# First-stage weights in three pieces, partly issued by ScalarE, with a second set of TensorE fillers

### What is the reference?

```python
fq, fk, fv, ff, dq, dk, dv, iq, ik, iw = jnp.split(x @ w_in, points, axis=-1)
# then: forgetting attention on fq, fk, fv, ff; an indexer (iq, ik, iw) that picks the top 256 keys,
# gathered attention on dq, dk, dv; output projection; layer norm; SwiGLU; layer norm
```

### What was edited?

The weights of the first stage come in three pieces: chunk 0, chunks 1 and 2, chunks 3 to 7. ScalarE issues the first piece; SyncE starts with x chunk 0, and then issues piece 2, x chunks 1 and 2, piece 3 and the other chunks. Within a piece the order is now `dk`, `dv`, `ik`/`ff`, for the transfers and for both parts. The constants' matmuls become 12 at the start and 4 more once the first low weights are there.

```diff
--- before.py
+++ after.py
@@ -69,10 +69,11 @@
 STORES = [(0, 2), (2, 4), (4, KD)]
 PARTS = 4
 RING = 3
-WARM_UP = 10
+WARM_UP = 12
+WARM_AGAIN = 4
 KEEP_WARM = (3, 8)
 UNSCALED = 3
-PIECES = [slice(0, 2), slice(2, KD)]
+PIECES = [slice(0, 1), slice(1, 3), slice(3, KD)]
 X_STEPS = KD + 1
 XR = 7
 VALUES = ["fv0", "fv1", "fv2", "fv3"]
@@ -281,7 +282,7 @@
 
 
         w_loaded = [sem(f"w_loaded{s}") for s in range(RING_2)]
-        ikff_loaded, w_dk_loaded, w_dv_loaded = ([sem(f"{name}_loaded{s}") for s in range(2)] for name in ("ikff", "w_dk", "w_dv"))
+        ikff_loaded, w_dk_loaded, w_dv_loaded = ([sem(f"{name}_loaded{s}") for s in range(len(PIECES))] for name in ("ikff", "w_dk", "w_dv"))
         first_hi_done, first_lo_done, query_loaded = sem("first_hi_done"), sem("first_lo_done"), [sem(f"query_loaded{s}") for s in range(2)]
         x_first_loaded = [sem(f"x_first_loaded{c}") for c in range(2)]
         x_loaded = [sem(f"x_loaded{s}") for s in range(XR)]
@@ -435,9 +436,9 @@
 
             def load_first(part):
                 ks = PIECES[part]
-                sp.dma_start(w_ikff[:, ks, :], d["w_ikff"][:, ks, :]).then_inc(ikff_loaded[part], 16)
                 sp.dma_start(w_dk[:, ks, :], d["w_in"][UNITS.index("dk") - 1][:, ks, :]).then_inc(w_dk_loaded[part], 16)
                 sp.dma_start(w_dv[:, ks, :], d["w_in"][UNITS.index("dv") - 1][:, ks, :]).then_inc(w_dv_loaded[part], 16)
+                sp.dma_start(w_ikff[:, ks, :], d["w_ikff"][:, ks, :]).then_inc(ikff_loaded[part], 16)
 
             def load_x(k):
                 if k >= XR:
@@ -453,12 +454,13 @@
                 sp.dma_start(d["fvT"][v * P:(v + 1) * P, :], vT[v % 2][:, :]).then_inc(v_stored[v % 2], 16)
 
 
-            load_first(0)
             for n, rows in enumerate(HALVES):
                 sp.dma_start(x_raw[0][:, rows], x_chunks[0][:, rows]).then_inc(x_first_loaded[n], 16)
+            load_first(1)
             load_x(1)
-            load_first(1)
-            for k in range(2, KD):
+            load_x(2)
+            load_first(2)
+            for k in range(3, KD):
                 load_x(k)
             load("fk0")
             for n, table in enumerate(("key_cos", "key_sin")):
@@ -568,12 +570,12 @@
 
             def first_high(part):
                 ks = PIECES[part]
-                act.wait_ge(ikff_loaded[part], 16)
-                nc.scalar.copy(first_hi[:, ks, R_IK:R_DV], w_ikff[:, ks, :]).then_inc(first_hi_done, 1)
                 act.wait_ge(w_dk_loaded[part], 16)
                 nc.scalar.copy(first_hi[:, ks, R_DK:R_IK], w_dk[:, ks, :]).then_inc(first_hi_done, 1)
                 act.wait_ge(w_dv_loaded[part], 16)
                 nc.scalar.copy(first_hi[:, ks, R_DV:ROWS_N], w_dv[:, ks, :]).then_inc(first_hi_done, 1)
+                act.wait_ge(ikff_loaded[part], 16)
+                nc.scalar.copy(first_hi[:, ks, R_IK:R_DV], w_ikff[:, ks, :]).then_inc(first_hi_done, 1)
 
             def x_high(k):
                 if k == 0:
@@ -655,11 +657,16 @@
                 nc.scalar.copy(vT[0][:, cols], pp[:, 6 + part % 2, 0:n]).then_inc(dv_out, 1)
 
             gates = slice(HD, HD + HEADS)
+            act.dma_start(w_dk[:, PIECES[0], :], d["w_in"][UNITS.index("dk") - 1][:, PIECES[0], :]).then_inc(w_dk_loaded[0], 16)
+            act.dma_start(w_dv[:, PIECES[0], :], d["w_in"][UNITS.index("dv") - 1][:, PIECES[0], :]).then_inc(w_dv_loaded[0], 16)
+            act.dma_start(w_ikff[:, PIECES[0], :], d["w_ikff"][:, PIECES[0], :]).then_inc(ikff_loaded[0], 16)
             first_high(0)
             x_high(0)
+            first_high(1)
             x_high(1)
-            first_high(1)
-            for k in range(2, KD):
+            x_high(2)
+            first_high(2)
+            for k in range(3, KD):
                 x_high(k)
             split_high(0)
             for b in range(0, KB, 2):
@@ -931,7 +938,13 @@
                     mm = nc.tensor.matmul(out, x[:, k, first_rows(b)], w[:, k, :], start=k == 0 and part == 0, stop=k == KD - 1 and part == 2)
                 return mm
 
+            def fill(times):
+                for _ in range(times):
+                    nc.tensor.matmul(pp[:, 7, 0:P], mean_of[:, :], mean_of[:, :], start=True, stop=True)
+
             def first_stage():
+                pe.wait_ge(first_lo_done, 3)
+                fill(WARM_AGAIN)
                 pe.wait_ge(first_hi_done, 3)
                 for b in range(KB):
                     if b % (KB // 2) == 0:
@@ -947,6 +960,8 @@
                     pe.wait_ge(x_lo_done, k + 2)
                     if k == PIECES[1].start:
                         pe.wait_ge(first_lo_done, 6)
+                    if k == PIECES[2].start:
+                        pe.wait_ge(first_lo_done, 9)
                     for b in range(KB):
                         mm = first_product(k, b, range(3))
                         if k == KD - 1:
@@ -1045,8 +1060,7 @@
 
 
             pe.wait_ge(zeroed, 1)
-            for _ in range(WARM_UP):
-                nc.tensor.matmul(pp[:, 7, 0:P], mean_of[:, :], mean_of[:, :], start=True, stop=True)
+            fill(WARM_UP)
             first_stage()
             queries("iq0")
             queries("iq1")
@@ -1376,7 +1390,7 @@
 
             def first_low(part):
                 ks = PIECES[part]
-                for n, (raw, cols) in enumerate(((w_ikff, slice(R_IK, R_DV)), (w_dk, slice(R_DK, R_IK)), (w_dv, slice(R_DV, ROWS_N)))):
+                for n, (raw, cols) in enumerate(((w_dk, slice(R_DK, R_IK)), (w_dv, slice(R_DV, ROWS_N)), (w_ikff, slice(R_IK, R_DV)))):
                     dve.wait_ge(first_hi_done, 3 * part + n + 1)
                     nc.vector.tensor_tensor(first_lo[:, ks, cols], raw[:, ks, :], f32(first_hi[:, ks, cols]), ALU.subtract).then_inc(first_lo_done, 1)
 
@@ -1391,9 +1405,11 @@
 
             first_low(0)
             x_low(0)
+            first_low(1)
             x_low(1)
-            first_low(1)
-            for k in range(2, KD):
+            x_low(2)
+            first_low(2)
+            for k in range(3, KD):
                 x_low(k)
             dve.wait_ge(angles_loaded, 32)
             for q in range(P // 32):
```

### What did one profiled run look like?

One profiled execution on the slowest core, in us unless ns is written; L12 is line 12 of the kernel. 1 busy time (PEld: TensorE's weight loads), 2 busy tenths in 40 slices (PEclk: granted clock), 3 DMA queues, 4 the chain that ended last, 5 costly groups with the idle time before them and its releaser, 6 DMA issues.

```text
span 388.1 us, 7294 instructions; the slowest of 8 cores (383.7 to 388.1 us)
## 1 busy us (share of the span) xinstructions
PE 371.1 (96%) x2957; PEld 341.9 (88%) x2957; DVE 202.7 (52%) x653; ACT 111.5 (29%) x211; POOL 28.4 (7%) x36
## 2 busy tenths in 40 slices
PE   4999999999999999998899999999999999999993
PEld 4999866899999999976676769999999999999992
DVE  1672460799999999995766674355000000001106
ACT  2651133661223114325545544024000000200003
POOL 0000320227232000000000000000000000000000
PEclk9999999999999999998999999999999999999998
DMA  6998132370163123499300970899999998880001
GB/s 155 326 322 177 43 96 38 141 199 28 58 220 109 44 71 127 166 332 290 115 2 6 315 251 31 257 291 344 333 339 303 318 372 280 276 281 27 2 0 56
DMA packets 20448, 69.27 MB, mean 179 GB/s; under 512 B 3320, under 2 KB 4216, under 8 KB 20160
## 3 DMA queue, kind: packets, MB, share of 16 engines
q1 hardware_dynamic: 20384, 68.75, 55.2%
q10 hardware_dynamic: 32, 0.07, 0.1%
HBM read 62.44 MB, written 6.37 MB: 177 GB/s over the span
## 4 chain that ended last, share of the span: by engine, by line
PE 65%; DVE 29%; issue 2%; DMA 2%; ACT 1%; SPq 0%; DVEq 0%
PE pp L1277 34%; DVE rank L1495 10%; PE pp L931 9%; PE pp L1167 4%; PE pp L1205 3%; PE pp L1118 3%; DVE cand L1514 3%; DVE place_sample L1498 2%; DMA x_raw<-in_xT 2%; DVE spare_sample L1504 1%; PE pp L972 1%; DVE gate L1487 1%; DVE flip L1508 1%; PE pp L1010 1%; DVE turn_sample L1501 1%
## 5 line engine op out<-in xcount | busy, mean ns | idle before, releaser
L916 PE MATMUL pp<-x_hi,w_hi 128*128 128x352 f32 x192 | 63.5, 331 | 0.0
L918 PE MATMUL pp<-x_hi,w_lo 128*128 128x352 f32 x192 | 61.8, 322 | 0.0
L917 PE MATMUL pp<-x_lo,w_hi 128*128 128x352 f32 x192 | 61.6, 321 | 0.0
L1277 PE MATMUL pp<-hT,w 128*128 128x132 f32 x512 | 58.1, 276 | 0.0
L1277 PEld LDWEIGHTS pp<-hT,w 128*128 128x128 f32 x512 | 57.8, 190 | 0.0
L1495 DVE TENSOR_SCALAR_CACHE_REDUCE rank<-score,cand 128x1024 f32<-128x1024 f32 x33 | 42.1, 1274 | 0.0
L916 PEld LDWEIGHTS pp<-x_hi,w_hi 128*128 128x128 f32 x192 | 36.0, 188 | 4.2 <-issue 3.9
L1830 DVE TENSOR_TENSOR acts<-silu,pp 128x132 f32<-128x132 f32 x19 | 5.6, 292 | 61.6 <-PE pp L1277 61.6
L917 PEld LDWEIGHTS pp<-x_lo,w_hi 128*128 128x128 f32 x192 | 36.2, 189 | 0.0
L918 PEld LDWEIGHTS pp<-x_hi,w_lo 128*128 128x128 f32 x192 | 36.0, 188 | 0.0
L1277 PE MATMUL pp<-acts,w 128*128 128x132 f32 x308 | 35.0, 276 | 0.0
(11 more groups left out here) (259 smaller groups left out, 582.2 us busy)
## 6 DMA issues: line engine op xcount, KB each, us to landing
w<-in_w_late SPq DMA_DIRECT2D x43, 512.0 KB, 11.7
w_raw<-in_w_in SPq DMA_DIRECT2D x16, 512.0 KB, 4.6
w<-in_w_down SPq DMA_DIRECT2D x14, 512.0 KB, 5.5
w_raw<-in_w_late SPq DMA_DIRECT2D x9, 512.0 KB, 10.0
x_raw<-in_xT SPq DMA_DIRECT2D x7, 528.0 KB, 11.8
w<-in_w_down SPq DMA_DIRECT2D x7, 384.0 KB, 5.0
out_fkT<-fox_kT SPq DMA_DIRECT2D x4, 528.0 KB, 2.7
out_fvT<-vT SPq DMA_DIRECT2D x4, 528.0 KB, 3.9
```

What stands on the lines that cost most here:

```text
L916: nc.tensor.matmul(out, hi[:, k, :], x_hi[:, k, rows], start=k == 0, stop=False)
L917: nc.tensor.matmul(out, hi[:, k, :], x_lo[:, k, rows], start=False, stop=False)
L918: mm = nc.tensor.matmul(out, lo[:, k, :], x_hi[:, k, rows], start=False, stop=k == KD - 1)
L1277: mm = nc.tensor.matmul(out, w_2[slot_2(j)][:, k - k0, :], right_k, start=start and k == k0, stop=stop and k == k1 - 1)
```

### How fast was the old version?

| what | value |
|---|---|
| median of 3 runs | 389.43 us (388.35 to 389.68) |
| profiled execution, its own time | 389.85 us |
| span of its slowest core (core 4) | 388.1 us |
| spans of the 8 cores | 383.7 to 388.1 us |
| busy: TensorE matmul | 371.1 us (96%) |
| busy: VectorE | 202.7 us (52%) |
| busy: ScalarE | 111.5 us (29%) |
| chain that ended last | PE 65%, DVE 29%, issue 2%, DMA 2%, ACT 1% |

### Faster or slower?

Change in run time: +0.88%.

The changed kernel took 393.15 us in the median, the kernel before 389.56 us beside it: a ratio of 1.0088 (95% interval 1.0064 to 1.0113), so about 3.4 us slower. The profiled execution took 393.29 us; its slowest core, core 0, had a span of 391.5 us.

The account below looks back on a forecast made before the run. TensorE was taken to bound the kernel from its first product on. An earlier, denser first stage, capped by x's arrival at about 1.8 us, carried 1.7 to the end: 389.4 less 1.7 is 387.7 us, between 386.3 and 389.3.

Parts of the forecast that it names:

- What bounds the kernel: Whole kernel: TensorE bounds it from its first product on, staying on the chain of waits for 34.02 us.
- x chunk 0 is issued 1.38 us earlier: Start of first stage: x chunk 0, issued at 2.12 us behind three weight transfers, goes up to 1.38 us earlier.
- The second fillers remove most of the 1.55 us: First products: chunk 0's 24 took 5.16 us against 3.61 per 24 later; second fillers remove most of the 1.55 excess.
- The arrival of x chunk 1 caps the gain: Chunk 1's products: low part ready at 12.7 to 14.1, say 13.4 us, against a start at 15.24 before.
- the earlier issue: x chunk 1's arrival: earlier issue takes back 1.38 us at most, against 0.5 us for 164 KB more weights ahead.
- The later cap, on chunk 3: Chunk 3's products: wanted at 20.6 us, low part ready at 20.62; before, they started near 22.46.
- The other side: First stage: two queues share sixteen engines, first weights or chunk 1 arrive some 2 us later; about 390.5 us, slower 0.08.

### Why was the prediction wrong?

The prediction was 387.7 us, 1.7 us faster; the change was 3.4 us slower. **The main cause: the first weights, issued by ScalarE beside x instead of ahead of it, landed last, and the first product waits for them.** Their last cast began at 6.9 to 11.2 us instead of 4.0 to 7.5. With only that issue put back on SyncE's queue ahead of x, the kernel took 391.02 us, 1.0033 times the kernel before, where the whole change took 1.0088 times: 2.1 of its 3.4 us. With the second set of fillers (matmuls on a constant tile, run just ahead of the first product) taken out as well, it took 1.0005 times.

- *What bounds the kernel: TensorE from its first product on.* Held. The first stage of the slowest core ended 3.55 us later and its span was 3.4 us longer. Behind the first stage a core took 340.2 to 344.1 us in both kernels, by whether three scans on VectorE met a subtraction on GpSimd, and whether the clock then fell. With the scans moved three rounds later, clear of it, every core of both kernels took 340.2 to 340.5 us, and the changed kernel was still 2.85 us slower (389.47 against 386.62 us).
- *x chunk 0 is issued 1.38 us earlier, since the first weights leave by ScalarE's queue, and the first product moves with it.* This is the step that failed. x did land earlier, its first half at 4.9 us instead of 9.3. But the product needs both, and the sum let the weights arrive for nothing: on the slowest core their last 36 KB took 9.5 us, against 3.9 us on a core where they went ahead of x on one queue. Between 3 and 5 us the two queues finished packet for packet (88 against 96, then 72 against 71). The Trainium skill says this under "DMA: Bandwidth & Descriptors", section "Queues, rings and completion order": each transfer engine takes turns between the queue rows at packet granularity, and SyncE's and ScalarE's rows run on the same sixteen engines. The counts agree. The turns are not all of it: from 5 to 7 us both queues together moved under 100 GB/s, and with the queues swapped, x by ScalarE and weights by SyncE, the last weight was cast at 7.1 us in the mean instead of 9.2 (6.6 before) and the kernel took 391.15 us. How the delay divides among these is open.
- *The second fillers remove most of the 1.55 us that chunk 0's 24 products took longer than those of a later chunk.* Wrong. On the slowest core its 24 products took 5.33 us against 5.16. The fillers wait for the last low weights, by when TensorE had been idle for 5.2 us and its clock was at the lower level (0.50). They held up the first product by 1.4 us while x's high part was already being made. With them alone taken out the kernel took 391.1 us, 1.0041 times the kernel before instead of 1.0088, though the products of chunk 0 then took 0.8 us longer in the mean.
- *The arrival of x chunk 1 caps the gain: its low part is ready at 12.7 to 14.1 us.* The mechanism held, the term was mis-sized. With the first weights put back on SyncE's queue the first product came at 7.9 us in the mean with the second fillers and 8.0 without (9.3 before), but chunk 1's low part was ready only at 14.3 to 15.3 us without them (12.3 to 13.7 before), and its products began at 14.7 or 14.8, against 14.8 before. The prediction priced the 164 KB more of weights ahead of it at 316 GB/s, 0.5 us, a rate read where large packets moved; with them ahead of it, in small packets, the chunk landed 1.5 us later in the mean. And the earlier issue gave nothing back: even in the changed kernel x chunk 1 was issued at 3.07 us, as before. So without its two costs the change had nothing to give. The later cap, on chunk 3, held nothing up; its low part, forecast at 20.62 us as before, came at 21.4 to 21.9, on one core 0.1 us ahead of its products.
- *The other side: two queues share the sixteen engines, the weights arrive 2 us later, TensorE slows again, 390.5 us.* That is what happened, with a mean delay of the first product of 2.2 us and 4.5 on one core. The mechanism was right, its chance (0.08 for slower) too small and its 390.5 us 2.6 us too low. The metric is the slowest core, and the change widened the spread of the first products from 1.8 us to 4.6 us.

### What carries over to other kernels?

Here a second queue brought a share of turns and no more bandwidth (220 GB/s in the first 20 us of the slowest core, 244 before): small packets that everything waits for did better ahead of the bulk on one queue than beside it. Small packets ahead of a chunk of x also cost more than their bytes: price them at a rate measured on such packets. Before an operand is made to start earlier, ask what its consumer waits for besides it, and what stands ahead of the operand after next. Fillers that waited for the last input ran at the low clock and stood in the way; where they ended before the inputs were there, a later wait put the slow stretch under products that counted.

### What did the runs show of the hardware?

The length of one wait did not settle whether the clock fell. With the first weights early and the second fillers kept, chunk 0 ran at full clock, TensorE then waited up to 2.9 us for chunk 1, and the clock was at 0.50 from 16 to 20 us on one core. Without those fillers another core had the full clock there after a wait of 2.6 us, and none of the eight lost it there, with waits of up to 3.0 us. What decides it is not shown.

The record of the clock can miss a slow stretch. In the kernel before, the slowest core's record reads 1.00 throughout its first 24 us, yet its first 8 products took 2.52 us, as long as the 2.54 us of the changed kernel at 0.50, while 8 products of x's low part took 1.37 us in both. In the kernel before, core 4 (timeline, then busy by stage, the third number from the end is the granted clock):

```profile
10.08 2.52 PE L931 MATMUL pp<-first_hi,x_hi 128*128 128x328 f32 x8 [4.45 <-ACT x_hi L582]
...
14.03 1.37 PE L931 MATMUL pp<-first_hi,x_lo 128*128 128x328 f32 x8
```

```profile
10.00:12.00 2.00, 1.92 (x7) 1.95 (x8) 1.39 (x2) 1.41 (x2) 0.00 (x0) 1.00 1.01 330
```

The pace of the matmuls was the safer sign here.

A two-input scan on VectorE and a two-input subtraction on GpSimd ran one after the other: a scan of 8x32 elements took 2357 ns instead of 192 where the subtraction (2.4 us alone, 3.05 in the meeting) had come between, and on other cores it was the subtraction that waited (it then took up to 4.2 us). The Trainium skill, "SBUF — State Buffer", section "Who interferes with whom", says that a VectorE instruction with two SBUF inputs and a GpSimd instruction that reads SBUF exclude each other. The trace agrees. On a core it cost 2.1 us, and 3.8 where the clock fell behind the 2 us wait. Moved three rounds later, clear of it, the scans made the kernel before 0.8% faster (386.62 us), which is more than the prediction hoped of the change itself.

Seven cores lost these 2 us in the changed kernel and 3 before. The scans had come 1.3 us later in the mean and the subtraction 0.5 us, so that it began more often ahead of the short scan. Not settled is why the subtraction moved less: the weights that release it come from a transfer, whose landing was spread over 3.6 us from core to core before and 5.2 after.
